# Hybrid decoder layer on eight cores: the clamp goes ahead of the low part on VectorE, and the output weights are split earlier

### What is the reference?

```python
def _stick_breaking_attention(q, k, v):        # 8 heads of 64, strictly causal
    z = jnp.einsum('bhqd,bhkd->bhqk', qb, kb)
    neg_log_keep = jnp.where(strict, jax.nn.softplus(z), 0.0)
    after = lax.cumsum(neg_log_keep, axis=3, reverse=True) - neg_log_keep
    log_w = jax.nn.log_sigmoid(z) - after
    w = jnp.where(strict, jnp.exp(log_w), 0.0)
    outs.append(jnp.einsum('bhqk,bhkd->bhqd', w, vb))
...
proj = jnp.einsum('bsd,de->bse', h_res, w_in[layer])      # 2048 x 1024 by 1024 x 4096
b_c, c_c, h_c, z_c, q, k, v, z_a = jnp.split(proj, 8, axis=-1)
conv_out = jax.nn.silu(z_c) * _short_conv(b_c, c_c, h_c, conv_w[layer])
attn_out = jax.nn.silu(z_a) * _stick_breaking_attention(q, k, v)
mix = jnp.concatenate([conv_out, attn_out], axis=-1)
sub = jnp.einsum('bse,ed->bsd', mix, w_out[layer])        # 1024 x 1024
h_res = _layer_norm(DEEPNORM_ALPHA * h_res + sub, ln_gain[layer], ln_bias[layer])
```

### What was edited?

On VectorE, the clamp of step n+2 and the units that end early in step n now come ahead of the low part of step n+1. The output weights are split in steps 9 to 18 in place of 16 to 21. Three of the eight chunks (6, 2, 3) have no slot of the weights' ring now: they are put into key tiles whose scores are all done, and ScalarE waits for the last scores on those keys (`z_ready`) before it writes there.

```diff
-    9: w(G_ZA, 2, 3),
-    10: w(G_C, 0) + w(G_H, 0),
+    9: w(G_ZA, 2, 3) + wo(6),
+    10: w(G_C, 0) + w(G_H, 0) + wo(2),
     11: w(G_C, 1),
     12: w(G_H, 1),
     13: w(G_C, 2),
-    14: w(G_H, 2),
-    15: w(G_C, 3),
-    16: w(G_H, 3) + wo(4),
-    17: wo(5, 0),
-    18: wo(1, 2),
-    19: wo(3),
-    20: wo(6),
-    21: wo(7),
+    14: w(G_H, 2) + wo(3),
+    15: w(G_C, 3) + wo(4),
+    16: w(G_H, 3) + wo(5, 0),
+    17: wo(1),
+    18: wo(7),
...
+OUT_IN_KEYS = {6: HALF - 1, 2: step_of(0, SUB), 3: step_of(0, 0)}
+W_SLOT_OF_LAST = KV_SLOTS
...
-    for i, c in enumerate((4, 5, 0, 1, 2, 3, 6, 7)):
-        slot = i if i < 4 else ring[i - 4]
+    for c, slot in zip((4, 5, 0, 1, 7), (*range(PAIRS), W_SLOT_OF_LAST)):
...
         def out_weights(c):
+            if c == 6:
+                return k_all[:, NKT - 2, 1, 0:HP, :], k_all[:, NKT - 2, 1, HP:PAIRS, :]
+            if c in OUT_IN_KEYS:
+                return tuple(k_all[:, 3 - c, i, 0:HP, :] for i in range(2))
...
+                if LOADS[i][0] == "wo" and LOADS[i][1] in OUT_IN_KEYS:
+                    act.wait_ge(z_ready, OUT_IN_KEYS[LOADS[i][1]] + 1)
                 nc.scalar.activation(split_place(i)[0], raw_view(i), ACT.Copy, scale=split_scale(i))\
                     .then_inc(high_done, 1)
...
             for n in range(NS):
                 if n + 1 < NS:
                     add_carry(n + 1)
-                    softplus_low(n + 1)
                 for u in ends_at(n, True):
                     take_unit(u)
                 if n + 2 < NS:
                     clamp(n + 2)
+                if n + 1 < NS:
+                    softplus_low(n + 1)
                 for i in splits_at(n):
                     split_low(i)
```

More of the change, by code:

```diff
@@ L322 @@
 W_SLOT, FREED_BY = plan_slots()
+assert all(SPLIT_AT["wo", c] >= n - 1 for c, n in OUT_IN_KEYS.items())
 def plan_ring():
@@ L479, in raw_view @@
             if load[0] == "wo":
-                return flat
+                return flat.rearrange("p (a t) -> p a t", a=2)
             if load[-1] is not None:
@@ L502, in out_weights @@
         def out_weights(c):
-            return tuple(t[:, W_SLOT["wo", c], :, :].rearrange("p c t -> p (c t)") for t in (w_hi, w_lo))
+            if c == 6:
+                return k_all[:, NKT - 2, 1, 0:HP, :], k_all[:, NKT - 2, 1, HP:PAIRS, :]
+            if c in OUT_IN_KEYS:
+                return tuple(k_all[:, 3 - c, i, 0:HP, :] for i in range(2))
+            return tuple(t[:, W_SLOT["wo", c], :, :].rearrange("p (a c) t -> p a (c t)", a=2) for t in (w_hi, w_lo))
         def mix_part(j):
@@ L609, in out_products @@
             def out_products(r, half, chunks):
-                tok, cols = slice(r * PART, (r + 1) * PART), slice(half * BANK, (half + 1) * BANK)
+                tok = slice(r * PART, (r + 1) * PART)
                 prods = []
@@ L615, in out_products @@
                     for m, (a, b) in enumerate(((mix_hi, hi), (mix_hi, lo), (mix_lo, hi))):
-                        prods.append((slice(0, BANK), a[:, c, tok], b[:, cols],
+                        prods.append((slice(0, BANK), a[:, c, tok], b[:, half, :],
                                       c == EARLY_CHUNKS[0] and m == 0, c == 2 * CHUNKS - 1 and m == 2))
```

### What does the profiler show before the change?

One profiled execution on the slowest core, in us unless ns is written; L12 is line 12 of the kernel. 1 busy time (PEld: TensorE's weight loads), 2 busy tenths in 40 slices (PEclk: granted clock), 3 DMA queues, 4 the chain that ended last, 5 costly groups with the idle time before them and its releaser, 6 DMA issues.

```text
span 341.3 us, 6602 instructions; the slowest of 8 cores (338.0 to 341.3 us)
## 1 busy us (share of the span) xinstructions
PE 324.1 (95%) x2842; PEld 216.6 (63%) x2842; DVE 203.8 (60%) x269; ACT 185.3 (54%) x252; POOL 53.6 (16%) x52
## 2 busy tenths in 40 slices
PE   6599999999999999999999999999999999996991
PEld 2388546844688756788874686567856577752440
DVE  2556466557735474465376635667857888776066
ACT  3445435445725564555574648746757776775011
POOL 4100000000011102202110120241221132242202
PEclk9999999999999999999999999999999999997898
DMA  6796677635510132031243031101213413201003
GB/s 156 191 282 184 192 199 235 206 105 145 156 72 2 63 123 62 3 123 51 76 126 120 8 120 63 37 27 61 63 63 108 139 50 118 84 30 35 0 0 123
DMA packets 11837, 34.15 MB, mean 100 GB/s; under 512 B 1568, under 2 KB 3104, under 8 KB 11808
## 3 DMA queue, kind: packets, MB, share of 16 engines
q1 hardware_dynamic: 11808, 33.73, 32.9%
HBM read 32.68 MB, written 1.05 MB: 99 GB/s over the span
## 4 chain that ended last, share of the span: by engine, by line
PE 77%; DVE 11%; ACT 4%; DMA 4%; issue 2%; SPq 1%; POOL 0%; DVEq 0%; ACTq 0%
PE proj L671 62%; PE arg L729 4%; DMA raw<-in_w_blocks_dram 4%; PE o_acc L758 3%; PE arg L700 3%; PE sums L724 2%; PE arg L796 2%; DVE sp L1036 2%; ACT sp_hi L878 1%; DVE sp L1002 1%; DVE sp_lo L1015 1%; DVE w_lo L979 1%; SPq L569 1%; ACT sp L867 1%; ACT sp L870 1%
## 5 line engine op out<-in xcount | busy, mean ns | idle before, releaser
L1207 POOL TENSOR_TENSOR wt_lo<-wt,wt_hi 128x640 f16<-128x640 f32 (+11 forms) x24 | 39.9, 1660 | 235.4 <-ACT wt_hi L896 235.4
L671 PE MATMUL proj<-w_hi,xt_hi 128*128 128x256 f16 x256 | 71.4, 279 | 5.0 <-DVE w_lo L979 5.0
L671 PE MATMUL proj<-w_lo,xt_hi 128*128 128x256 f16 x256 | 71.3, 278 | 0.0
L671 PE MATMUL proj<-w_hi,xt_lo 128*128 128x256 f16 x256 | 71.3, 278 | 0.0
L979 DVE SCALAR_TENSOR_TENSOR w_lo<-raw,w_hi 128x1024 f16<-128x1024 f32 (+2 forms) x48 | 51.3, 1090 | 9.1 <-ACT w_hi L823 6.7
L671 PE MATMUL proj<-xo_hi,w_hi 128*128 128x256 f16 (+1 forms) x192 | 53.3, 277 | 0.0
L671 PE MATMUL proj<-xo_lo,w_hi 128*128 128x256 f16 (+1 forms) x192 | 53.2, 277 | 0.0
L671 PE MATMUL proj<-xo_hi,w_lo 128*128 128x256 f16 (+1 forms) x192 | 53.2, 277 | 0.0
L671 PE MATMUL proj<-xt_hi,w_hi 128*128 128x512 f16 x128 | 48.6, 380 | 0.0
L671 PE MATMUL proj<-xt_lo,w_hi 128*128 128x512 f16 x128 | 48.5, 379 | 0.0
L671 PE MATMUL proj<-xt_hi,w_lo 128*128 128x512 f16 x128 | 48.5, 379 | 0.0
(11 more groups left out here) (107 smaller groups left out, 459.4 us busy)
## 6 DMA issues: line engine op xcount, KB each, us to landing
raw<-in_w_blocks_dram SPq DMA_DIRECT2D x28, 512.0 KB, 4.7
raw<-in_x_blocks_dram SPq DMA_DIRECT2D x14, 512.0 KB, 4.4
raw<-in_w_out_dram SPq DMA_DIRECT2D x8, 512.0 KB, 3.8
raw<-in_x_own_dram SPq DMA_DIRECT2D x4, 288.0 KB, 4.1
raw<-in_w_blocks_dram SPq DMA_DIRECT2D x8, 128.0 KB, 4.0
raw<-in_w_blocks_dram SPq DMA_DIRECT2D x4, 256.0 KB, 6.2
raw<-in_x_own_rows_dram SPq DMA_DIRECT2D x2, 512.0 KB, 4.3
out_dram<-raw SPq DMA_DIRECT2D x4, 256.0 KB, 2.1
```

The lines of the kernel that those rows point to most:

```text
L671: last = mm(proj[bank(u)][:, cols], lhs, rhs, start=start, stop=stop, skip_group_check=True)
L1207: nc.gpsimd.tensor_tensor(seen(wt_lo[:, n % 2, :], n), seen(wt[:, :], n), seen(wt_hi[:, n % 2, :], n), ALU.subtract).then_inc(wtl_done, 1)
```

### What were the times without the change?

| what | before |
|---|---|
| time, median of 3 | 343.06 us (342.88 to 399.23) |
| profiled execution: its own time | 343.4 us |
| its span (slowest core, core 6) | 341.3 us |
| spans of the 8 cores | 338.0 to 341.3 us |
| granted TensorE clock, mean of each core | 0.974 to 0.994 |
| TensorE busy | 324.1 us, 95% |
| VectorE busy | 203.8 us, 60% |
| ScalarE busy | 185.3 us, 54% |
| GpSimd busy | 53.6 us, 16% |
| from HBM | 32.68 MB read, 99 GB/s with what is written |

### What was predicted before the run?

TensorE was taken to set the pace almost everywhere, busy 95% of the span. From 343.1 us, 2.5 us for the last step's wait gave 340.6, and 0.4 us for the clock gave 340.2 us, range 337.8 to 342.8.

### Faster or slower?

Change in run time: -1.0%.

The time fell by 1.0%: the ratio of after to before is 0.990, with a 95% interval of 0.987 to 0.993, or 3.5 us (2.6 to 4.5) of 344. The medians of seven runs each are 341.58 and 344.22 us. Some runs of a program on eight cores are disturbed (one die at a lower clock, 365 to 400 us); the ratio and all that follows use the others, whose median is 340.8 us after the change.

The account below looks back on a forecast made before the run.

Parts of the forecast that it names:

- its term was 2.5 us: Last attention step: most of TensorE's 2.8 us wait for the last low part goes, taking 2.5 us off 343.1.
- TensorE sets the pace elsewhere, and the other steps only move slack: Outside the last step's wait: TensorE is busy 95% of the span, so the change only moves slack there.
- The way to a slower kernel: Low part behind the clamp and splits' backlog in steps 9, 10, 16: 0.5 us waits in ten steps, 345.5 us.
- The clamp first fills VectorE's idle time and shortens the chain by 2 to 2.8 us: Step 23's chain: clamp starts some 2 us sooner, last low part comes 2 to 2.8 us earlier.
- The split lay mostly under exp and ln, so it adds little by itself: Last output-weight split, 1.66 us on VectorE, about 1 us on ScalarE: removing it adds little; guard still waited 0.64 us.
- No new wait over 0.5 us: Earlier steps: up to one more split each (1.3 us of VectorE), but no new TensorE wait over 0.5 us.
- only once: Attention steps: TensorE waits for the low part of a step only once, 2.8 us, at the last step.
- The clock, counted with 0.4 us: Behind the last step's wait: a shorter wait may keep the granted clock up; 0.4 us of gain counted.
- 0.82 and 2.9 us of loss: Granted clock of 0.82 in the 16 us behind the wait, put at a loss of 2.9 us.

### Why was the prediction right, and where a step of it failed?

The forecast was 340.2 us, 2.9 us faster, within 337.8 to 342.8 us; measured were a ratio of 0.990 (3.5 us) and a median of 340.8 us.

**The main cause.** TensorE had one long wait in the attention steps, 2.8 us for VectorE's low part of the last step, and the change takes it away: from the `tri` product of step 22 to that of step 23 it was 8.73 us before and is 5.51 us now, on every core. That is 3.22 us. Just before it, between the `tri` products of steps 16 and 22, 0.45 us was lost (48.81 to 49.26 us), so the direct gain, without the clock, is 2.77 us. The forecast named this wait, and its term was 2.5 us.

**TensorE sets the pace elsewhere, and the other steps only move slack.** Right: from step 0 to step 16 the change made 0.01 us of difference (181.16 and 181.17 us), though one chunk more is split in each of the steps 9, 10, 14 and 15 and the low part now stands behind the scores of mid-step. The way to a slower kernel, a wait of 0.5 us in ten steps, did not come; it was priced at 345.5 us, where 340.6 and ten times 0.5 make 345.6.

**The clamp first fills VectorE's idle time and shortens the chain by 2 to 2.8 us.** The clamp did move forward: counted from step 0, it starts 3.50 us earlier (229.44 against 225.94 us) and the last low part 3.10 us earlier (237.43 against 234.33 us), a little more than forecast. But the clamp alone does not do it, as the next point shows.

**"The split lay mostly under exp and ln, so it adds little by itself."** This step failed. It was read from a guard that still waited 0.64 us for `ln` behind the split, which holds for the old order only. With the splits moved and the old order kept, the time from the `tri` product of step 16 to that of step 23 fell by just 0.57 us, and the guard waited 2.21 us. With the new order and the splits left in their steps it fell by just 0.83 us, and TensorE still waited 1.9 us. Once the clamp is early, the split of ScalarE stands ahead of exp and that of VectorE ahead of the guard: with the new order alone exp of the last step began 1.53 us behind the end of the clamp, as ScalarE's split ended, where in the changed kernel it began 0.03 us behind it. Both parts together gave 2.77 us, so 1.37 us, half of it, need both. With the whole change but one split put back into step 21, the time from step 22 to step 23 was 6.32 us in place of 5.51 us. The forecast counted almost the whole of the shorter chain as the clamp's. That its sum came out near is luck in this step: both parts were in the change.

**"No new wait over 0.5 us."** Missed by a little: TensorE waits 0.6 us ahead of the sums of step 22, where it had waited 0.2 us, which the forecast's "only once" had passed over. Behind the clamp, VectorE's low part fell on GpSimd's subtraction of the weights and took 2.77 us in place of 1.16 us. With GpSimd held until VectorE was done, it took 1.15 us, and the stretch from step 16 to step 22 took 48.56 us in place of 49.26 us: this cost is 0.70 us, and it is left in the kernel.

**The clock, counted with 0.4 us.** Before, the granted clock fell to half behind the wait on four cores of eight in the profile, and from step 23 to the end these took 28.2 to 29.4 us where the others took 26.5 to 26.6. The forecast's 0.82 and 2.9 us of loss were those of the worst core; the mean core of that profile lost 0.98 us. After, no core falls and all take 26.6 to 26.7. With the wait left in place but filled with ten matmuls that nobody reads, no core fell either, so the idle time is the cause. It is worth 1.25 us in the mean span of a core (340.16 against 338.91 us), but the time counts the slowest core alone, and there the filled kernel's ratio to before was 0.998 (0.995 to 1.001), not clear of no change. For the mean core the sums close. With the order alone, in whose profile no core fell, 0.83 and 1.25 make 2.08 us, and 2.21 us were measured (340.16 less 337.95); with the splits alone, where the clock still fell, 0.57 us stand against 0.60 (340.16 less 339.56). For the whole change 2.77 and 1.25 make 4.02 us against 3.95 (340.16 less 336.21), though the four runs behind 336.21 were taken at another time and scatter by some 0.4 us. How much of the 3.5 us of the metric is the clock's was not settled: the direct part leaves 0.7 us for it, and the filled kernel gave 0.7 us there, with an interval from 1.6 us of gain to 0.3 us of loss.

### What carries over to other kernels?

A wait behind an instruction tells what that instruction is worth only in the order that the trace has: when one thing on a chain is moved, price the next ones again as if it were gone, for what lay in its shadow comes into the light. Two small moves that give 0.8 and 0.6 us alone can give 2.8 us together. And when an instruction moves on one engine, look at what runs beside it on the others at its new time, not only at what it waits for.

### What did the runs show of the hardware?

VectorE's subtraction of two SBUF operands (960 columns) took 1.15 us alone and 2.77 us beside a GpSimd subtraction of 1.89 us; a split, which reads two SBUF operands as well, took 1.21 us alone and 2.45 us beside one. Which of the two starts first matters, as far as the profile's rough spans of GpSimd can show it: GpSimd's started at 301.21 and ended at 303.10 us, VectorE's started at 301.34 and ended at 304.11, 1.0 us behind GpSimd's end, as if it had stood still until then; in step 19 of the same kernel VectorE's started 0.50 us ahead of GpSimd's and took 1.01 us, and GpSimd's took 2.03 us, where it took 1.65 us in the kernel in which it came first. The clamp, which reads PSUM alone, took 1.23 us in the kernel before although GpSimd was busy beside it (302.37 to 304.40 us). The Trainium skill, "GPSIMD Engine Reference", section "Key points", says that GpSimd shares its SBUF interfaces with VectorE and contends with VectorE instructions that have two SBUF inputs; these rows agree.

The clock of TensorE went from 2.4 to 1.2 GHz behind one idle wait of 2.7 to 2.8 us, on four cores of eight in one profile and seven of eight in another, and on none behind a wait of 1.9 us or behind the same gap filled with matmuls. It cost 1.5 to 2.8 us. The Trainium skill, "TensorE: Matmul & The Clock Gate", section "Part 1: The HAM clock gate", says that the array's clock is gated to half by default and that activity releases it; both levels show here, in matmuls of 512 columns at 0.43 and at 0.21 us.

In the seven profiles the cores reach step 0 between 70.6 and 76.6 us, 1.6 to 4.5 us apart within one run, and TensorE's waits for the first splits come to 3.9 to 8.5 us. In six of the seven the core that comes last to step 0 is the one that sets the time; in the profile of the kernel before it is core 6, which came at 73.2 us (the last at 73.8 us) and lost most by the clock.
